# The opening of a two-block transformer kernel in another order: memory turned before its norm

**Trace summary.** The page is one execution under the profiler, slowest core; times in us unless marked ns, Lnnn a source line. Parts: engine busy times, 40 slices in busy tenths (PEclk is TensorE's granted clock), DMA queues, the critical chain, the costliest instruction groups (busy, mean ns, idle before and its releaser), DMA issues.

```text
span 3522.5 us, 42005 instructions
## 1 busy us (share of the span) xinstructions
PE 3430.8 (97%) x15760; PEld 2828.7 (80%) x15760; DVE 2235.7 (63%) x2049; ACT 1399.9 (40%) x1083; POOL 489.3 (14%) x287
## 2 busy tenths in 40 slices
PE   7999999999999999989998999999999999999997
PEld 6888887887888788778877888888888888888886
DVE  5674545787887887755565494544666655555555
ACT  6334343443333333343454334444333333333332
POOL 2000003300000000100000187663000000000000
PEclk9999999999999999999999999999999999999999
DMA  6555556878887888644444455777666565555552
GB/s 247 187 189 194 181 195 216 299 290 309 314 315 295 310 314 308 239 157 164 153 179 173 168 214 214 239 236 259 233 226 226 197 222 201 202 202 202 199 199 91
DMA packets 149673, 789.04 MB, mean 224 GB/s; under 512 B 14440, under 2 KB 48104, under 8 KB 62404
## 3 DMA queue, kind: packets, MB, share of 16 engines
q1 hardware_dynamic: 86796, 611.14, 47.7%
q0 software_dynamic: 25472, 145.12, 11.2%
q10 hardware_dynamic: 37312, 31.46, 2.8%
HBM read 751.96 MB, written 35.71 MB: 224 GB/s over the span
## 4 chain that ended last, share of the span: by engine, by line
PE 91%; DVE 3%; ACT 3%; issue 2%; DMA 1%; POOL 0%; DVEq 0%; SPq 0%; POOLq 0%; ACTq 0%
PE ps L1651 28%; PE ps L1653 28%; PE ps L1652 28%; PE ps L1679 2%; PE ps L2114 2%; ACT hi L516 2%; PE ps L1823 1%; DVE y L1581 1%; DMA adaraw<-in_w_ada 0%; DVE lo L940 0%; PE ps L1783 0%; PE ps L1760 0%; DVE adaacc L1169 0%; PE ps L1939 0%; ACT gst L526 0%
## 5 line engine op out<-in xcount | busy, mean ns | idle before, releaser
L516 ACT CAST hi<-raw 128x2048 fp32r<-128x2048 f32 x576 | 1099.6, 1910 | 1876.9 <-PE ps L1653 1876.9
L940 DVE TENSOR_TENSOR lo<-raw,hi 128x2048 fp32r<-128x2048 f32 x496 | 1135.9, 2292 | 888.7 <-ACT hi L516 874.8
L1651 PE MATMUL ps<-hi,hTh 128*128 128x512 f32 x3008 | 1191.0, 396 | 3.8 <-DVE hTl L948 3.8
L1653 PE MATMUL ps<-hi,hTl 128*128 128x512 f32 x3008 | 1174.6, 390 | 0.0
L1652 PE MATMUL ps<-lo,hTh 128*128 128x512 f32 x3008 | 1174.0, 390 | 0.0
L1651 PEld LDWEIGHTS ps<-hi,hTh 128*128 128x128 f32 x3008 | 566.6, 188 | 127.1 <-issue 9.5
L1653 PEld LDWEIGHTS ps<-hi,hTl 128*128 128x128 f32 x3008 | 566.0, 188 | 119.1
L1652 PEld LDWEIGHTS ps<-lo,hTh 128*128 128x128 f32 x3008 | 566.7, 188 | 112.9
L1651 PE MATMUL ps<-hi,pactTh 128*128 128x512 f32 x1024 | 403.3, 394 | 7.5 <-DVE pactTl L1574 4.6
L381 POOL TENSOR_TENSOR lo<-raw,hi 128x2048 fp32r<-128x2048 f32 x80 | 372.7, 4660 | 265.7 <-ACT hi L516 265.7
L1652 PE MATMUL ps<-lo,pactTh 128*128 128x512 f32 x1024 | 400.2, 391 | 0.0
(11 more groups left out here) (320 smaller groups left out, 2250.0 us busy)
## 6 DMA issues: line engine op xcount, KB each, us to landing
raw<-in_w_peer SPq DMA_DIRECT2D x256, 1024.0 KB, 4.8
raw<-in_w_ffn SPq DMA_DIRECT2D x132, 1024.0 KB, 6.1
adaraw<-in_w_ada POOLq DMA_DIRECT2D x96, 1024.0 KB, 5.8
raw<-in_w_first SPq DMA_DIRECT2D x88, 1024.0 KB, 4.8
raw<-in_w_second SPq DMA_DIRECT2D x72, 1024.0 KB, 4.8
raw<-in_w_merge SPq DMA_DIRECT2D x28, 1024.0 KB, 6.3
w_scratch<-wst ACTq DMA_DIRECT2D x32, 512.0 KB, 3.3
wc<-w_scratch POOLq DMA_DIRECT2D x32, 512.0 KB, 4.8
```

The costliest lines, as they stand in the source:

```text
L516: nc.scalar.copy(hi[:, s, :], raw[:, s, :]).then_inc(hi_done, 1)
L940: V.tensor_tensor(lo[:, s, :], raw[:, s, :], hi[:, s, :].bitcast(F32), ALU.subtract).then_inc(lo_done, 1)
L1651: T.matmul(out, th[stat], hi[:, s, cut], start=start, stop=False)
L1653: return T.matmul(out, tl[stat], hi[:, s, cut], start=False, stop=stop)
```

**Old kernel.**

| what | value |
|---|---|
| time, median of 3 runs | 3528.14 us (3524.77 to 3528.97) |
| profiled execution | 3524.06 us, span 3522.5 us |
| TensorE (PE) busy | 3430.8 us, 97% |
| VectorE (DVE), ScalarE (ACT), GpSimd (POOL) busy | 63%, 40%, 14% |
| ScalarE rounds a piece | 1910 ns |
| VectorE, GpSimd takes a piece's rest | 2292 ns, 4660 ns |
| VectorE takes a fold's rest, ScalarE rounds a fold | 1.22 us, 1.05 us |
| eight turns of a fold, when TensorE is under way | 0.87 to 0.89 us |
| TensorE's start of quad 0's first piece, of quad 2's first piece | 27.57 us, 80.68 us |
| one matmul after the next on the chain of waits, 28.3 to 31 us, later | 0.43 us, 0.23 us |
| granted TensorE clock, 0 to 28 us, whole run | 1.00, 0.992 |

**Computes.**

```python
def rms_norm(x, g):
    xf = x.astype(jnp.float32)
    y = xf * lax.rsqrt(jnp.mean(xf * xf, axis=-1, keepdims=True) + EPS)
    return (y * g.astype(jnp.float32)).astype(x.dtype)
...
        h = rms_norm(x, g_mix[layer])
        proj = h @ w_in[layer]
        qa, ka, va, qb, kb, vb, qc, gt = [proj[..., offs[i]:offs[i + 1]] for i in range(len(IN_SPLITS))]
...
        mkv = rms_norm(mem, g_mem[layer]) @ w_mem_kv[layer]
        kc = rms_norm(split_heads(mkv[..., :C_W], C_HEADS), g_kc[layer])
        vc = split_heads(mkv[..., C_W:], C_HEADS)
        qc = rms_norm(split_heads(qc, C_HEADS), g_qc[layer])
...
```

**Modification.** The memory is turned as it is loaded, one 512-column group at a time, without being scaled by row first; its sums of squares are taken meanwhile, and one over the root (`rmem`) is applied by row when quads 0 and 1 leave PSUM, one row half at a time. The rests of quad 0's pieces move from GpSimd to VectorE. Quad 0's chunk goes to a buffer of its own (`gst`), so that it no longer waits for the last fold of x, and its turn on TensorE moves from behind quad 1 to behind the second piece of quad 2. The loads are issued in the order memory group, weight piece, and so on; x follows quad 1's first piece, and ten small constant loads move from the SyncE queue to GpSimd's. The product of the relative biases goes from behind quad 0's second piece to behind its last, and the turns of x from around quad 1's first piece to behind its second and third. Quad 2's first two pieces are rounded between x's scaling and its folds.

```diff
@@ -278,6 +279,7 @@
     warm = small("warm", [P, 1])
     sq = small("sq", [P, TOK, 4])
     rstd = small("rstd", [P, 2, TOK])
+    rmem = small("rmem", [P, 2, TOK])
     hss = small("hss", [P, 3, 8])
     cs = small("cs", [P, 16])
     modT = small("modT", [P, 4, 16])
...
@@ -337,8 +339,10 @@
             for c in range(4):
                 cut = slice(512 * c, 512 * c + 512)
                 sp.dma_start(memraw[:, :, cut], t["mem"].rearrange("(k p) d -> p k d", p=P)[:, :, cut])\
-                    .then_inc(sem(f"mem_in{c // 2}"), 16)
-            sp.dma_start(cols[:], t["cols"]).then_inc(sem("cols_in"), 16)
+                    .then_inc(sem(f"mem_in{c}"), 16)
+                sp.dma_start(raw[:, c, :], t["w_first"][c]).then_inc(raw_in[c], 16)
+                if c == 0:
+                    sp.dma_start(cols[:], t["cols"]).then_inc(sem("cols_in"), 16)
 
             def load(src, q, n):
 
...
@@ -347,14 +351,13 @@
                         sp.wait_ge(lo_done, 4 * q + (s - 3))
                     sp.dma_start(raw[:, s, :], src[4 * n + s]).then_inc(raw_in[s], 16)
 
-            load(t["w_first"], 0, 0)
+            sp.wait_ge(lo_done, 1)
+            sp.dma_start(raw[:, 0, :], t["w_first"][4]).then_inc(raw_in[0], 16)
             sp.dma_start(x[:], t["x"].rearrange("(k p) d -> p k d", p=P)).then_inc(sem("x_in"), 16)
-            for dst, src in ((anti, "anti"), (cs, "c"), (iota, "iota"), (causal, "causal"), (tabs, "rel_bias"),
-                             (oneh, "oneh"), (dmask, "dmask"), (rope, "rope")):
-                sp.dma_start(dst[:], t[src]).then_inc(sem("const_in"), 16)
-            sp.dma_start(gb[:, 0, :], t["g_qb"].to_broadcast([P, HD])).then_inc(sem("const_in"), 16)
-            sp.dma_start(gb[:, 1, :], t["g_kb"].to_broadcast([P, HD])).then_inc(sem("const_in"), 16)
-            with sp.Fori(1, Q_BRANCH) as n:
+            for s in range(1, 4):
+                sp.wait_ge(lo_done, s + 1)
+                sp.dma_start(raw[:, s, :], t["w_first"][4 + s]).then_inc(raw_in[s], 16)
+            with sp.Fori(2, Q_BRANCH) as n:
                 load(t["w_first"], n, n)
             with sp.Fori(0, Q_FFN - Q_BRANCH) as n:
                 load(t["w_merge"], n + Q_BRANCH, n)
...
@@ -382,9 +385,12 @@
                     .then_inc(lo_done, 1)
 
 
-            for s in range(4):
-                rest_piece(0, s)
-
+            pool.wait_ge(sem("mem_in2"), 16)
+            for dst, src in ((tabs, "rel_bias"), (oneh, "oneh"), (dmask, "dmask"), (anti, "anti"), (cs, "c"),
+                             (iota, "iota"), (causal, "causal"), (rope, "rope")):
+                pool.dma_start(dst[:], t[src]).then_inc(sem("const_in"), 16)
+            pool.dma_start(gb[:, 0, :], t["g_qb"].to_broadcast([P, HD])).then_inc(sem("const_in"), 16)
+            pool.dma_start(gb[:, 1, :], t["g_kb"].to_broadcast([P, HD])).then_inc(sem("const_in"), 16)
 
             pool.wait_ge(sem("bvec"), 1)
             pool.dma_start(bias_d, bvec[:]).then_inc(sem("bias_st"), 16)
...
@@ -542,7 +548,7 @@
                 scaled(0)
                 scaled(1)
                 if held is not None:
-                    round_piece(*held)
+                    held()
                 for g in range(4):
                     fold_hi(f0 + g, dst_t, 4 * g)
                     between(g)
...
@@ -554,41 +560,64 @@
                 nc.scalar.copy(dst[:, at0:at0 + 4, :], fold[:, f % 2]).then_inc(sem("fold_hi"), 1)
 
             act.wait_ge(sem("ident_in"), 16)
+            nc.scalar.activation(warm[:], ident[:, 0:1], ACT.Sqrt).then_inc(sem("warm"), 1)
+            for g in range(2):
+                round_piece(0, g)
+                fold_hi(FOLD_MEM + g, memTh, 4 * g)
+            for g in range(2):
+                round_piece(0, 2 + g)
+                act.wait_ge(sem(f"mem_in{g}"), 16)
+                squares(0, g, memraw)
+            for g in (2, 3):
+                fold_hi(FOLD_MEM + g, memTh, 4 * g)
+            for g in (2, 3):
+                act.wait_ge(sem(f"mem_in{g}"), 16)
+                squares(0, g, memraw)
+            round_piece(1, 0)
+            act.wait_ge(sem("ms_done"), 1)
+            nc.scalar.activation(rmem[:, 0, :], ssum[:], ACT.Sqrt).then_inc(sem("root_done"), 1)
+            act.wait_ge(sem("x_in"), 16)
             for c in range(4):
-                act.wait_ge(sem(f"mem_in{c // 2}"), 32)
-                squares(0, c, memraw)
-
-            def while_memory_folds(g):
-                round_piece(0, g)
-                if g == 2:
-                    act.wait_ge(sem("x_in"), 16)
-                    for c in range(4):
-                        squares(1, c, x)
-
-            norm(0, memraw, FOLD_MEM, memTh, between=while_memory_folds)
-            for s in range(2):
-                round_piece(1, s)
-            act.wait_ge(sem("fold_tr"), FOLD_X)
-            norm(1, x, FOLD_X, hTh, (1, 2), lambda g: round_piece(1, 3 + g) if g < 1 else None)
+                squares(1, c, x)
+                if c % 2:
+                    round_piece(1, 1 + c // 2)
+
+            def memory_out(dst, b):
+                act.wait_ge(sem("rstd_done"), 1)
+                for k in range(TOK):
+                    ins = nc.scalar.activation(dst(k), ps[:, b + k, :], ACT.Copy, scale=rmem[:, 1, k:k + 1])
+                ins.then_inc(sem("chunk_out"), 1)
+
+            def between_scales_and_folds():
+                round_piece(1, 3)
+                act.wait_ge(piece_used, 4)
+                memory_out(lambda k: gst[:, k, :], 0)
+                round_piece(2, 0)
+                round_piece(2, 1)
+
+            norm(1, x, FOLD_X, hTh, between_scales_and_folds)
+            round_piece(2, 2)
 
             for q in range(Q_GATES):
                 if q >= 1:
-                    for s in range(4):
+                    for s in range(3 if q == 1 else 0, 4):
                         round_piece(q + 1, s)
                 act.wait_ge(piece_used, 4 * q + 4)
                 if q in head_quads:
                     n = head_quads.index(q)
-                    if n == 0:
+                    if n == 1:
                         act.wait_ge(sem("fold_lo"), FOLD_O)
-                    else:
+                    if n >= 2:
                         act.wait_ge(sem("head_tr"), n)
-                    nc.scalar.copy(stage[:], pair(2 * (q % 2))).then_inc(sem("chunk_out"), 1)
+                    if n >= 1:
+                        nc.scalar.copy(stage[:], pair(2 * (q % 2))).then_inc(sem("chunk_out"), 1)
                     act.wait_ge(sem("head_ms"), n + 1)
                     nc.scalar.activation(hss[:, 1, :], hss[:, 0, :], ACT.Sqrt).then_inc(sem("head_root"), 1)
+                elif q == 1:
+                    act.wait_ge(sem("bias_st"), 16)
+                    memory_out(lambda k: vC[:, k].rearrange("p h d -> p (h d)"), 2)
                 else:
-                    if q == 1:
-                        act.wait_ge(sem("bias_st"), 16)
-                    dst = vC[:] if q == 1 else vAB[:, :, 4 * (q - 8):4 * (q - 8) + 4, :]
+                    dst = vAB[:, :, 4 * (q - 8):4 * (q - 8) + 4, :]
                     src = pair(2 * (q % 2)).rearrange("p k (h d) -> p k h d", d=HD)
                     nc.scalar.copy(dst, src).then_inc(sem("chunk_out"), 1)
 
...
@@ -956,13 +985,20 @@
                     dve.wait_ge(sem("fold_hi"), f - 1)
                     dve.wait_ge(sem("fold_lo"), f - 1)
 
-            def stats(u):
+            def mean_squares(u):
 
                 dve.wait_ge(sem("sq_done"), 8 * u + 8)
                 step(V.tensor_reduce(ssum[:], sq[:], AX.X, ALU.add))
                 V.tensor_scalar(ssum[:], ssum[:], 1.0 / D, EPS, ALU.mult, ALU.add).then_inc(sem("ms_done"), 1)
+
+            def one_over_root(u):
                 dve.wait_ge(sem("root_done"), u + 1)
-                V.reciprocal(rstd[:, 1, :], rstd[:, 0, :]).then_inc(sem("rstd_done"), 1)
+                to = rmem if u == 0 else rstd
+                V.reciprocal(to[:, 1, :], to[:, 0, :]).then_inc(sem("rstd_done"), 1)
+
+            def stats(u):
+                mean_squares(u)
+                one_over_root(u)
 
             def folds(u, f0, scale_at, shift, scale_tile=None, between=lambda g: None):
 
...
@@ -988,24 +1024,44 @@
                 between(3)
 
             step(V.memset(ones[:], 1.0))
-            stats(0)
             dve.wait_ge(sem("cols_in"), 16)
-            folds(0, FOLD_MEM, C_GMEM, None)
-            stats(1)
+            for g in range(4):
+                f = FOLD_MEM + g
+                fold_ready(f, f + 1)
+                for k in range(4):
+                    ins = V.tensor_scalar(fold[:, f % 2, k], quarters(fold_bank(f))[:, k],
+                                          cols[:, C_GMEM + 4 * g + k:C_GMEM + 4 * g + k + 1], None, ALU.mult)
+                ins.then_inc(sem("fold_t"), 1)
+                if g < 2:
+                    rest_piece(0, g)
+                    fold_lo(f, (memTl, memTh), 4 * g)
+                if g == 1:
```

(85 more changed lines are left out.)

**Predicted.** TensorE was taken to bound the kernel: first product 12.9 us earlier, quads 0 and 1 as before (about 52 us, to 67), less a 0 to 3 us wait; net gain 9 to 13 us, predicted 3517 us.

**Outcome.** About level: a run takes 0.36% less time than it did.

The changed kernel takes 3513.78 us (median of 8 runs, 3510.52 to 3518.12), the kernel before 3527.80 us (8 runs, 3520.50 to 3528.97). The ratio is 0.9964 with a 95% interval of 0.9955 to 0.9973: 14 us faster.

What follows compares the result with a forecast made beforehand.

Steps and rivals of the forecast that it cites:

- The first product: Opening: TensorE's first product at about 14.7 us, 12.9 earlier, after the first weight piece lands at 9.
- The rests on VectorE: Opening, before the first product: VectorE's rest of the piece takes 2.3 us and of the fold 1.2.
- What is given back: Before quad 2: x's landing, its statistics and quad 2's work ahead put the last fold's rest at 67 to 70 us.
- x's late landing: Opening loads: x lands behind five weight pieces, at 33 to 36 us.
- The wait that remains: In front of quad 2: TensorE waits 0 to 3 us for the rest of x's last fold.
- The strongest way to slower: End of quad 0: late constant loads delay bias product and x's statistics, holding TensorE 20 us; about 3535 us.

**Why the prediction was right in the time, and where it was wrong.**

The kernel became 14 us faster (3527.80 to 3513.78 us) because TensorE, which from its third group of four weight pieces (quad 2) on waits for little, begins that group 13.9 us earlier, at 66.78 instead of 80.68 us. A piece is a block of 128 x 2048 weights; a fold is four turned tiles of the memory or of x; a rest is what remains of either behind its rounding; a quad's product fills a chunk of PSUM, which is copied out to a buffer. 3517 us were predicted, a gain of 9 to 13 us; the 14.0 us lie a little above that. No one part did it. Let a short operation of ScalarE at 633 us, which occurs once, be a mark; the changed kernel is 12.7 us ahead there. The earlier opening alone keeps 5.7 us of it, which was measured by putting quad 0's chunk back into the old buffer and the roundings for quad 2 back behind x's folds (3518.59 us, 6.7 us below the kernel before beside it). The other 7.0 us are those of this buffer and of these roundings.

**The first product.** It was forecast at 14.7 us, 12.9 earlier, as a sum of the first weight piece's landing (9), ScalarE's rounding of the piece (1.9) and of the fold (1.05), and VectorE's two rests (2.3 and 1.2). These add up to 15.45, not 14.7. It came at 14.36, 13.2 earlier: the rounding began at 8.95, the piece's rest at 10.88, the fold's at 13.09. The fold's rounding ran beside the piece's rest (from 10.96 us), so it is no term of the sum, and the rest of it gives 14.4. The path held, but for that term. Left out was that the gains, a small load that landed at 9.17 us, held VectorE as long as the weight piece did.

**What it is owed to.** The prediction said that the change takes the norm out of TensorE's path, and left it there. With the norm put back in front and the loads in the old order the kernel took 3520.08 us, 8.2 us at the mark behind the changed one; with the old loads alone 3517.08 us, 4.9 behind. With the old loads the norm by itself was therefore worth 3.3 us, since an early turn then waits 9.09 us for the first weight piece's rest and the fold's. The new order of the loads, in which a weight piece follows the first quarter of the memory, was worth 4.9 at the mark. The norm matters above all because without it TensorE can begin on a quarter of the memory; this last is argued, as the norm with the new loads was not run.

**The rests on VectorE.** The prediction counted 2.3 us in place of GpSimd's. With the four rests back on GpSimd the first product came 2.7 us later (17.05), about 0.5 of it by a later landing. It would have come some 1.1 us later if VectorE had taken the fold's rest beside GpSimd. But VectorE's subtraction of 1024 columns took 4.44 us instead of 1.22 while GpSimd worked on its own, and the kernel before has one that took 5.38. The Trainium skill, SBUF — State Buffer, section SBUF: two separate sides, says that VectorE and GpSimd share a pair of ports to SBUF, that an operation of VectorE with two inputs from there and one of GpSimd that reads there exclude each other, and that the later one waits for the whole of the earlier. The trace agrees: the subtraction ended 1.1 us after GpSimd's piece.

**What is given back: the step that failed.** The prediction counted x's late landing, its statistics behind the product of the relative biases (bias product), and the two pieces of quad 2 that are rounded ahead of x's folds, with the rest taken there, as a delay of these folds, and gave the new buffer no price at all. The runs showed the reverse for the roundings, and no cost of the others. x's last fold follows TensorE's last turns of x, which stand behind quad 1's third piece and waited for nothing: its rest ended 1.0 us after the start of quad 1's last product with the roundings ahead (66.7 us) and without them (67.7). Without the roundings ahead TensorE waits 3.62 us in front of quad 2 for its first piece, instead of 0.67. With quad 0's chunk in the old buffer it waits 2.41 us, since quad 2 writes the same PSUM banks and the chunk can be copied out only behind x's last fold. With the lower clock behind these waits the two are worth about 4.4 and 3.3 us, and together 7.0. The forecast time was reached because the sum supposed a quad 2 that begins where quad 1 ends, and these two parts are what make that so. They remove a wait that the new opening would have brought: in the kernel before the last turn of x ended 17 us ahead of quad 2, and TensorE went from quad 1 to quad 2 without a wait; in the changed kernel it ended some 6 us ahead.

**The wait that remains.** 0 to 3 us were forecast in front of quad 2, 0.67 were measured. That the forecast holds is in part luck, since it was priced from x's landing. x was expected at 33 to 36 us and landed at about 30.8 (issued at 13.57, 17.2 us to landing), because the loads ran faster than the 329 GB/s that the kernel before moved in its first 28 us: 399 GB/s from 6.4 to 30.8 us. But the wait was the same 0.67 us with the old loads and with the norm put back, and it comes from the turns' place in quad 1.

**The strongest way to slower.** It was that the ten constant loads on GpSimd's queue come late and hold the bias product. GpSimd issued them from 14.62 to 20.03 us, the last took 9.4 us to land, and the bias product ran at 39.54 directly behind quad 0. It did not happen. The move of these loads, and that of the bias product, were not run alone.

**The clock.** The prediction left out that idle time in front of quad 2 costs twice. With the old buffer TensorE was idle for 2.41 us, and then, from 71.25 to 74.66 us, a matmul followed the last after 0.43 us instead of 0.23, with a granted clock of 0.64 between 70 and 74 us: about 1.6 us more. Behind the 3.62 us of the run without roundings ahead the granted clock was 0.57 there, and about 1.4 us were lost. The Trainium skill, TensorE: Matmul & The Clock Gate, Part 1, says that TensorE falls to 1.2 GHz when it has been idle and comes back to 2.4 GHz after some time of work; the two paces of the trace stand in about that ratio.

**What to carry to other kernels.**

Where the engine that bounds a kernel is busy from some point on, price a change by when that point begins, and ask of each part whether the point still comes early without it: here an opening that was 13 us earlier would have kept 5.7 us at the mark, had the two waits at its other end (for quad 0's buffer and for quad 2's roundings) not gone too. A factor by row can be applied behind a product instead of in front of it; that pays most where it lets the loads be interleaved, so that the first product needs a quarter of the data and one weight piece. A rounding or a copy in front of a busy stretch belongs into the time in which its engine waits, not behind the last thing that the stretch waits for.

**What the runs showed of the hardware that was not expected.**

- A subtraction on VectorE of 128 x 1024 values took 4.44 us beside GpSimd's subtraction, 1.22 without it.
- 2.41 us of idling in front of quad 2, with quad 0's chunk in the old buffer, were followed, from 71.25 to 74.66 us, by half of TensorE's pace (0.43 instead of 0.23 us from one matmul to the next) at a granted clock of 0.64; the 0.67 us in the changed kernel were not, its granted clock stayed at 1.00.
- On the first products of a run the pace is also 0.43 us, and there the granted clock in the profile's rows says 1.00. This pace lasted until 17.5 to 19.9 us in four kernels with the same opening, and alone moved quad 1's end by up to 1 us.
